# Streaming encoder layer on 8 cores: loads, turns and stores of the tail in other places, and the sample's transposes between halves of the last products

## The chip, the cores and the metric

One Trainium2 chip, all 8 cores, one program. Each core works on 4096 of the 2 x 16384 prompt rows and on one of the 8 samples. The metric is the device time in microseconds of the slowest core; times are given as the median of several runs, and the profile shows one execution of its own.

## The reference

One layer of an encoder, on a long prompt and on a short sample step with caches:

```python
u = rms_norm(h, g_in) @ w_in           # 5376 columns: qA kA vA zA qB kB vB zB gate_A gate_B
oa = band_attention(rms(qa), rms(ka), va, alibi, sink)   # 8 q heads, 2 kv heads, own chunk + 2 before
ob = band_attention(rms(qb), rms(kb), vb, rel_bias)      # 8 heads, own chunk + 8 before (chunk = 64)
branch_a = (oa * silu(za)) @ w_o_win ; branch_b = (ob * silu(zb)) @ w_o_band
h = h + (sigmoid(ga) * branch_a + sigmoid(gb) * branch_b) @ w_out
h = h + sigmoid(rms_norm(h, g_ple) @ w_ple_gate) * (p @ w_ple)
```

The sample (64 rows for each core) does the same with cached keys and values of 128 rows (mixer A) and 512 rows (mixer B) ahead of its own. Outputs are the new h of both and the last keys and values.

## The kernel before

**Tiles.** A core walks over 36 tiles of 128 rows, numbered t: 0 to 3 are rows ahead of its own part, of which only keys and values are needed, 4 to LAST = 35 are its own, and SM = 36 is the sample. The weights (bf16) stay in SBUF. For each tile TensorE computes the input projection in pieces (v, k, a, qb, qa, za, zb, g0 to g3), the scores and weighted values of the two mixers (`scores`, `pv`; A is mixer A with u = 0, 1, B is mixer B with u = 2 to 6), then ow and ob (the two branch projections), out (w_out), pg (the gate of the layer embedding) and ple.

**Order.** Everything is written out by hand: each engine has its own list of steps, and semaphores tie the lists together. An engine runs its list in order, so a step that waits holds all that stands behind it. A loop over t = 7 to 34 interleaves tile t's attention, tile t+1's input projection and tile t-1's last products. Before the loop stand the first tiles with the loading of the weights; behind it a tail is written out for t = 35 and the sample.

**Who does what.** TensorE (PE) computes products, with PSUM banks that the class `Banks` hands out: the next bank is the one given back longest ago, unless `choose` names one, and taking it means waiting for its last reader. ScalarE (ACT) does exp, tanh and squares; VectorE (DVE) norms, residual sums and gates; GpSimd (POOL) powers by -0.5, `gated` (the attention output times the gate z, which writes zs) and the loads that turn float32 into bf16. SyncE (SP) issues plain loads and stores and DMA transposes, here called turns (`turn`, L2054): `z_turn` writes the transposed zs into actT for ow and ob, `m_turn` the merged branches for out, `h_turn` the residual for pg.

**Front.** At the end of the first tiles SP turns zs of tile 6, stores y(4) and y(5) and loads x(7) and x(8) into the three buffers xb. x(8) takes the place of y(5), and `x_load` waits for that store. The first reader of x(8) is ACT's square `xs(8)` (L1015), in the iteration t = 7 behind the exp `e(7, 2)` (L1079). From it come the norms of tile 8, `norm(8, "qa")` (L1391) among them, which frees the PSUM bank that out(6) takes.

**Tail.** Around t = 35 the sample's cached keys are loaded by POOL (`ck_load(0..3)` for mixer B into skb, L2015; ckw for mixer A into ska, L2024), turned by SP (`skaT`, `skbT`) and multiplied by a gain (skaT on ACT, L1305; skbT on DVE, L1765). SP waits with one semaphore for all five loads, turns them all, stores the last rows of vbs and then turns zs of tile 35, for which pg(34) on PE must have read actT. `ow(35)` needs the first of these turns. The sample's score u = 0 needs skaT; its g0 product takes the PSUM bank of the sample's z, which DVE reads at L1758, behind ACT's tanh L1307, which stands behind L1305. The sample's last products are `s_dense` (L944), their transposes on PE `s_tr` (L955); `z_tr` (L402) transposes mbuf for tile 35. The `ss` product (L977) sums ACT's squares over partition pairs. DVE copies transposes to SBUF with `s_at` (L1724) and `at` (L1545); `s_zb` (L1730) writes the sample's gated values.

## Time and profile before

| | us |
|---|---|
| median of the runs | 1190.78 |
| lowest, highest of 3 | 1189.01, 1241.65 |
| the profiled execution, its own time | 1192.0 |
| its span on the slowest core (core 3) | 1190.5 |
| its spans on the other cores | 1181.2 to 1186.4 |
| busy in core 3: TensorE, VectorE, ScalarE, GpSimd | 96%, 61%, 53%, 39% |

The span runs from the first to the last instruction of a core; 1.5 us of the execution's time lie around it. The times of rows are microseconds from the start of a core's span. L followed by a number is a line of the kernel before. Matmul records overlap slightly, since they are pipelined. A product is recorded as psmm or pst after the PSUM tensor that it writes.

### The profile page before, as it was taken

The numbers are of one execution on the slowest core, as the hardware profiler recorded it, in microseconds if no ns is written. First come the engines' busy times: TensorE is split into PE (matmuls) and PEld (weight loads), VectorE is DVE, ScalarE is ACT, GpSimd is POOL, SyncE is SP. The second block draws the span as 40 slices with busy tenths as digits, with TensorE's granted clock in tenths as the row PEclk, the third lists the DMA queues.
The fourth block names the chain that finished last, engine by engine and source line by source line (L and its number), as shares of the span: only waits on it lengthen the run. The fifth ranks groups of instructions, "written<-read, shape, count | busy, mean of one in ns | idle before, by whom it ended". The sixth has DMA issues, their size and how long they took to land.

```text
span 1190.5 us, 24047 instructions; the slowest of 8 cores (1181.2 to 1190.5 us)
## 1 busy us (share of the span) xinstructions
PE 1146.0 (96%) x8216; PEld 558.7 (47%) x8216; DVE 726.2 (61%) x1492; ACT 633.4 (53%) x982; POOL 462.3 (39%) x518
## 2 busy tenths in 40 slices
PE   4989999999999999999999999999999999999977
PEld 2544444444444444444444444444444444444433
DVE  3665645666665556656665556666655567676555
ACT  3674445555545555555546555555455545555442
POOL 4743214434443334434443344334433344444340
PEclk9999999999999999999999999999999999999989
DMA  9999343333433333334333333334334323343491
GB/s 189 197 179 168 61 110 72 71 64 84 88 76 83 83 79 67 75 70 87 83 76 83 83 76 70 66 82 88 76 81 85 80 64 93 89 105 80 100 135 58
DMA packets 177894, 108.82 MB, mean 91 GB/s; under 512 B 155824, under 2 KB 161072, under 8 KB 175696
## 3 DMA queue, kind: packets, MB, share of 16 engines
q1 hardware_dynamic: 159520, 73.17, 25.8%
q0 software_dynamic: 18256, 34.12, 18.9%
q8 instruction: 69, 1.13, 0.4%
q14 instruction: 49, 0.40, 0.2%
HBM read 80.83 MB, written 21.50 MB: 86 GB/s over the span
## 4 chain that ended last, share of the span: by engine, by line
PE 86%; DMA 7%; DVE 2%; POOL 2%; issue 2%; ACT 1%; SPq 1%; ACTq 0%; POOLq 0%; DVEq 0%
PE psmm L345 35%; PE psmm L506 15%; PE pst L506 11%; PE pst L345 11%; PE pso L485 4%; DMA W_out<-w_out 4%; PE pss L442 3%; PE psmm L523 2%; POOL st L1860 1%; DMA W_in<-w_in 1%; PE pss L433 1%; DMA actT<-zs 1%; SPq L2054 1%; DMA y<-xb 1%; PE pst L442 1%
## 5 line engine op out<-in xcount | busy, mean ns | idle before, releaser
L345 PE MATMUL psmm<-W_in,xT 128*128 128x512 bf16 x1976 | 475.1, 379 | 1.6 <-DVE qkn L1391 0.9
L345 PEld LDWEIGHTS psmm<-W_in,xT 128*128 128x128 bf16 x1976 | 172.8, 98 | 190.1 <-issue 12.3
L1082 ACT ACTIVATE ET<-pss 128x1024 bf16<-128x1024 f32 x157 | 160.4, 1021 | 127.9 <-PE pss L442 125.9
L1860 POOL TENSOR_TENSOR st<-st,mhalf 128x8 f32<-128x8 f32 (+1 forms) x137 | 192.3, 1409 | 42.2 <-DVE st L1370 39.2
L345 PE MATMUL pst<-W_in,xT 128*128 128x512 bf16 (+1 forms) x800 | 168.0, 348 | 0.8 <-DVE xT L1350 0.5
L1871 POOL TENSOR_TENSOR zs<-ont,zs 128x256 bf16<-128x256 f32 x126 | 83.9, 666 | 191.3 <-DVE ont L1466 191.2
L1100 ACT ACTIVATE tg<-psmm,st 128x512 bf16<-128x512 f32 x94 | 64.6, 687 | 155.9 <-PE psmm L345 155.9
L1440 DVE TENSOR_TENSOR ET<-ET,tabAs 128x1024 bf16<-128x1024 bf16 x64 | 44.3, 692 | 136.4 <-ACT ET L1082 136.4
L506 PE MATMUL psmm<-W_out,actT 128*128 128x512 bf16 x496 | 114.0, 381 | 1.6 <-DVE qkn L1391 1.4
L506 PE MATMUL pst<-W_pg,actT 128*128 128x512 bf16 x496 | 112.9, 379 | 1.1 <-DVE actT L1545 0.5
L1528 DVE SCALAR_TENSOR_TENSOR psmm<-t1t,psmm 128x512 f32<-128x512 f32 x63 | 41.1, 692 | 99.8 <-PE psmm L523 99.8
L345 PEld LDWEIGHTS pst<-W_in,xT 128*128 128x128 bf16 x800 | 71.0, 98 | 51.2 <-issue 1.5
L1851 POOL TENSOR_TENSOR st<-st,mhalf 128x2 f32<-128x2 f32 x37 | 27.3, 738 | 157.2 <-DVE st L1355 157.1
L1117 ACT ACTIVATE t1t<-pst,stq 128x512 f32<-128x512 f32 x62 | 42.5, 686 | 79.9 <-PE pst L506 79.9
L1440 DVE TENSOR_TENSOR ET<-ET,tabBs 128x1024 bf16<-128x1024 bf16 x64 | 46.5, 727 | 62.1 <-ACT ET L1082 61.0
L1366 DVE TENSOR_REDUCE st<-scr 128x8 f32<-128x512 f32 (+1 forms) x137 | 79.3, 579 | 6.5 <-ACT scr L1025 6.5
L485 PEld LDWEIGHTS pso<-vb,ET 128*128 128x128 bf16 x1280 | 60.4, 98 | 38.5 <-issue 2.2
L506 PEld LDWEIGHTS psmm<-W_out,actT 128*128 128x128 bf16 x496 | 47.9, 98 | 60.7 <-DVE qkn L1391 8.5
L506 PEld LDWEIGHTS pst<-W_pg,actT 128*128 128x128 bf16 x496 | 48.2, 98 | 59.3 <-issue 1.0
L1466 DVE SCALAR_TENSOR_TENSOR ont<-pso,st,stq 128x256 f32<-128x256 f32 (+1 forms) x130 | 62.9, 484 | 4.8 <-DVE stq L1462 0.3
L1370 DVE TENSOR_SCALAR st<-st 128x8 f32<-128x8 f32 (+1 forms) x137 | 62.9, 459 | 4.9
L485 PE MATMUL pso<-vb,ET 128*128 128x65 bf16 x1280 | 65.3, 194 | 0.4 <-DVE ET L1440 0.3
(268 smaller groups left out, 1571.4 us busy)
## 6 DMA issues: line engine op xcount, KB each, us to landing
y<-xb SPq DMA_DIRECT2D x32, 512.0 KB, 3.1
xb<-xm SPq DMA_DIRECT2D x29, 512.0 KB, 4.1
W_in<-w_in POOLq DMA_DIRECT2D x9, 1024.0 KB, 34.1
xT<-xmT POOLq DMA_DIRECT2D x28, 256.0 KB, 4.5
W_out<-xh POOLq DMA_DIRECT2D x4, 512.0 KB, 9.1
pT<-pmT POOLq DMA_DIRECT2D x32, 64.0 KB, 2.7
W_out<-w_out POOLq DMA_DIRECT2D x2, 1024.0 KB, 44.0
W_pg<-w_pg POOLq DMA_DIRECT2D x2, 1024.0 KB, 35.5
```

The source lines that it names most:

```text
L345: i = pe.matmul(bank[:, 0:w], xa[:, c * 128:(c + 1) * 128], W_in[ri][:, c, :], start=(c == 0), stop=(c == 7))
L442: i = pe.matmul(ps[:, hh * 512 + hq * 128:hh * 512 + (hq + 1) * 128], kbT[rows, slot_b(kt), cs], qbT[par][rows, cs], start=True, stop=True)
L485: i = pe.matmul(ps_o[:, hq * 65:(hq + 1) * 65], E[:, hh * 512 + hq * 128:hh * 512 + (hq + 1) * 128], v_ap, start=(u == first and hq == 0), ...
L506: i = pe.matmul(bank[:], actT[:, (k0 + c) * 128:(k0 + c + 1) * 128], Wt[:, c, nb * 512:(nb + 1) * 512], start=(c == 0), stop=(c == kc - 1))
L1082: act.activation(out=E[:], in_=s_bank(t, u), func=AF.Exp)._wait_ge(m_sc, g).then_inc(a_e, 1)
L1100: act.activation(out=tg[t % 2][:, i * 512:(i + 1) * 512], in_=ps_mm[bank_of[f"g{i}", t]][:], func=AF.Tanh, scale=rxh_of(t))._wait_ge(mm["g ...
L1366: dve.tensor_reduce(out=a_, in_=v3(scr[scr_of[nm, t]][:, 0:64 * nh], 64), axis=AX.X, op=ALU.add)._wait_ge(sqd, n_(t)).then_inc(d_rd, 1)
L1370: dve.tensor_scalar(out=a_, in0=a_, scalar1=st[:, st_of(t) + 55:st_of(t) + 56], scalar2=None, op0=ALU.add)._wait_ge(d_rd, rd_n[0]).then_in ...
L1440: dve.tensor_tensor(out=E[:], in0=E[:], in1=tab[:, rel * 1024:(rel + 1) * 1024], op=ALU.mult)._wait_ge(a_e, nsc(t, u)).then_inc(d_em, 1)
L1466: dve.scalar_tensor_tensor(out=v3(ont_of(t, j)[ps, :], 64), in0=o3[:, :, 0:64], scalar=st[ps, st_of(t) + 56:st_of(t) + 57], in1=rd.unsquee ...
L1860: pool.tensor_tensor(out=st[:, o + 26 + c:o + 26 + c + nh], in0=st[:, o + c:o + c + nh], in1=mhalf[:, 0:nh], op=ALU.pow)._wait_ge(rdy, n_( ...
L1871: pool.tensor_tensor(out=z_ap, in0=on3, in1=z_ap, op=ALU.mult)._wait_ge(d_on, npv(t, j)).then_inc(p_zs, 1)
```

## The change

- **SP, front:** y_store(4) and x_load(7) stand ahead of the turns of zs(6), and y_store(5) ahead of the second one.
- **Load of ckw:** POOL issues it ahead of cached-key loads 2 and 3, with a semaphore of its own. SP turns ska as soon as that load is there, and waits for the other four after it.
- **Gain of skaT:** from ACT to DVE, ahead of the sample's z.
- **SP, tail:** the two turns of zs(35) stand ahead of the store of vbs.
- **PE, last products:** the second half of out(35, 1) stands behind the transpose of the sample's zs; the first transpose of mbuf stands between the sample's ow and ob.
- **Banks:** named ones for the last transpose, the ss product and the two last products of the sample.
- **ACT and DVE:** tanh `tp(35, 0)` ahead of the sample's square; the copy `s_at(8)` ahead of `x1(35, 1)`.

```diff
@@ -797,7 +798,7 @@
                 for_a = u < 2
                 if u == 0:
                     pe.wait_ge(a_qa, 5)
-                    pe.wait_ge(a_ska, 1)
+                    pe.wait_ge(d_ska, 1)
                 if u == 1:
                     pe.wait_ge(a_ka, na(SM))
                 if u == 2:
@@ -932,7 +933,6 @@
             dense(t, "out", 1, 0, 4)
             s_pv("B", 1, [2, 3, 4, 5, 6])
             dense(t, "out", 0, 4, 8, hi_there(t, 1))
-            dense(t, "out", 1, 4, 8)
 
 
             def s_dense(nm, Wt, lhs, kc, done_n, let_go, *ready):
@@ -957,9 +957,10 @@
                 banks.ended(("st", n_))
 
             s_tr(8, zs[SM % 2], (d_zsm, 2), (p_zs, npz(SM, 1)))
+            dense(t, "out", 1, 4, 8)
             s_dense("ow", W_ow, lambda c: sA[:, c * 128:c * 128 + 64], 4, 1, (d_ow, n2(SM, 0)), (d_at, 8))
+            z_tr(9, ("th", t, 0), mbuf, 0, (a_hc, nq(t)))
             s_dense("ob", W_ob, lambda c: sA[:, c * 128 + 64:c * 128 + 128], 4, 1, (d_ob, n2(SM, 0)))
-            z_tr(9, ("th", t, 0), mbuf, 0, (a_hc, nq(t)))
             z_tr(9, ("th", t, 1), mbuf, 1, (d_hc, nq(t)))
             dense(t, "pg", 0, 0, 4, (a_at, 8))
             dense(t, "pg", 1, 0, 4)
@@ -970,11 +971,14 @@
                     (d_at, 10))
             dense(t, "pg", 1, 4, 8)
             ple(t)
+            banks.choose(bank_of["out", SM])
             s_tr(11, sM[:, 512:1024], (a_hc, nq(SM)))
+            banks.choose(bank_of["st", 11], bank_of["pg", t, 0], bank_of["pg", t, 1])
             bank = take(("ss", SM), (d_hs, nq(SM)))
             pe.wait_ge(a_hs, nq(SM))
             pe.wait_ge(d_m2, 3)
             pe.matmul(bank[:, 0:1], pairm, stq[:, 10:11], start=True, stop=True).then_inc(m_ss, 1)
+            banks.ended(("ss", SM))
             s_dense("pg", W_pg, lambda c: sA[:, (c % 4) * 128 + (c // 4) * 64:(c % 4) * 128 + (c // 4) * 64 + 64], 8, 1,
                     (a_tp, n2(SM, 0)), (d_at, 11))
             s_dense("pl", W_pl, lambda c: pT[SM % 2][:, c * 128:c * 128 + 64], 2, 1, (d_x2, n2(SM, 0)),
@@ -1302,7 +1306,6 @@
             e(t, 6)
             q_out(SM, "qb"); q_out(SM, "qa")
             kb_out(SM); ka_out(SM)
-            act.mul(skaT, skaT, gcol[:, 0:1])._wait_ge(tr_ska, 16).then_inc(a_ska, 1)
             buf = take(("za", SM), (d_z, nz(SM, 0)))
             act.activation(out=buf[:], in_=ps_mm[bank_of["z", SM]][:], func=AF.Tanh, scale=rxh_of(SM))._wait_ge(
                 mm["z"], nz(SM, 0)).then_inc(a_tz, 1)
@@ -1320,9 +1323,10 @@
             at(9, ("th", t, 0), 16, (mm["out"], n2(t, 1)))
             Xs = xball[:, SM % 3, 0:512]
             act.copy(sM[:, 512:1024], Xs)._wait_ge(d_x1, n2(SM, 0)).then_inc(a_hc, 1)
+            tp(t, 0)
             act.activation(out=sT[:, 0:256].bitcast(BF16), in_=Xs, func=AF.Square, accum_out=stq[:, 10:11])._wait_ge(
                 d_ob, n2(SM, 0)).then_inc(a_hs, 1)
-            tp(t, 0); tp(t, 1)
+            tp(t, 1)
             act.wait_ge(p_rh, nq(SM))
             act.activation(out=sT[:, 0:512], in_=ps_mm[bank_of["pg", SM]][:], func=AF.Tanh, scale=stq[:, 11:12])._wait_ge(
                 mm["pg"], n2(SM, 0)).then_inc(a_tp, 1)
@@ -1753,6 +1757,8 @@
             v_keep(SM)
             em(t, 3)
             on(t, 2)
+            dve.tensor_scalar(out=skaT, in0=skaT, scalar1=gcol[:, 0:1], scalar2=None, op0=ALU.mult)._wait_ge(
+                tr_ska, 16).then_inc(d_ska, 1)
             dve.wait_ge(tr_lo, 16 * ntr(SM - 2, 0))
             dve.wait_ge(tr_hi, 16 * ntr(SM - 2, 0))
             dve.scalar_tensor_tensor(out=zs[SM % 2][:, 0:512], in0=scr[scr_of["za", SM]][:], scalar=1.0,
@@ -1777,8 +1783,9 @@
                                   op=ALU.add).then_inc(d_m2, 1)
             on(SM, 2, slice(64, 128)); s_zb(2)
             on(SM, 3, slice(64, 128)); s_zb(3)
-            x1(t, 0); x1(t, 1)
+            x1(t, 0)
             s_at(8, 15, 0)
+            x1(t, 1)
             h_cast(t)
             h_sum(t)
             at(9, ("th", t, 1), 17, (mm["out"], n2(t, 1)))
@@ -2017,11 +2024,11 @@
             ck_load(0); ck_load(1)
             rs(SM, "qa")
             rs(SM, "k")
+            pool.wait_ge(mm["qa"], nq(SM))
+            pool.dma_start(out=ska, in_=ckw[:, :]).then_inc(ld_cka, 16)
             ck_load(2); ck_load(3)
             gated(t, 1)
             rs(SM, "a")
-            pool.wait_ge(mm["qa"], nq(SM))
-            pool.dma_start(out=ska, in_=ckw[:, :]).then_inc(ld_ck, 16)
             pool.memset(svb[:, :, :, 64:65].rearrange("p s h e -> p (s h) e"), 1.0).then_inc(p_con, 1)
             pool.memset(sva[:, :, 64:65], 1.0).then_inc(p_con, 1)
             pool.wait_ge(p_con, 5)
@@ -2095,10 +2102,11 @@
                 sp.dma_start(out=xball[:, t % 3, :], in_=src).then_inc(ld_x[t % 3], 16)
 
             sp.dma_start(out=cons[:], in_=consd).then_inc(ld_cons, 16)
+            y_store(4); x_load(7)
             z_turn(6, 0)
-            y_store(4); x_load(7)
+            y_store(5)
             z_turn(6, 1)
-            y_store(5); x_load(8)
+            x_load(8)
 
             for t in range(7, LAST):
                 n = t + 1
@@ -2129,14 +2137,15 @@
             sp.wait_ge(a_xs, nkv(SM))
             sp.dma_start(out=xball[:, SM % 3, 0:512], in_=xsp).then_inc(ld_xsp, 16)
             h_turn(t - 1, 0); h_turn(t - 1, 1)
-            sp.wait_ge(ld_ck, 16 * 5)
+            sp.wait_ge(ld_cka, 16)
             turn(skaT, ska, tr_ska)
+            sp.wait_ge(ld_ck, 16 * 4)
             for i in range(4):
                 turn(skbT[:, i * 512:(i + 1) * 512], skb[:, i * 512:(i + 1) * 512], tr_sk)
+            z_turn(t, 0)
+            z_turn(t, 1)
             sp.wait_ge(d_vf, 5)
             sp.dma_start(out=vbs[448:512, :], in_=vf_of(SM)[0:64, :]).then_inc(st_kvv, 16)
-            z_turn(t, 0)
-            z_turn(t, 1)
             y_store(t - 1)
             sp.wait_ge(p_kf, 5)
             sp.dma_start(out=kbs[448:512, :], in_=kf_of(SM)[0:64, :]).then_inc(st_kv, 16)
```

The names of the semaphores change with it: `ld_cka` is new, and `d_ska` takes the place of `a_ska`.

## Rows read from the trace of the kernel before

**Rows 1.** Cores: span and mean granted TensorE clock.

```profile
core 0: 1186.4 us, clock 0.996
...
core 3: 1190.5 us, clock 0.995
```

**Rows 2.** Windows, core 3: stretch, length, busy time by engine, PEclk, DMA share, GB/s.

```profile
300.00:1060.00 760.00, 759.35 (x5396) 368.00 (x5394) 475.07 (x977) 416.33 (x631) 296.88 (x320) 1.00 0.37 80
...
1150.00:1160.00 10.00, 6.66 (x49) 3.13 (x50) 3.83 (x10) 1.67 (x4) 0.66 (x1) 0.66 1.70 205
```

**Rows 3.** Timeline of TensorE, core 3, front: start, length, group, [idle before <-releaser].

```profile
173.02 1.89 PE L506 MATMUL psmm<-W_ob,actT 128*128 128x512 bf16 x8
...
182.88 2.76 PE L506 MATMUL psmm<-W_out,actT 128*128 128x512 bf16 x12 [1.43 <-DVE qkn L1391]
```

**Rows 4.** Timeline of ScalarE, core 3, front.

```profile
176.70 1.11 ACT L1079 ACTIVATE ET<-pss,cons_s 128x1024 bf16<-128x1024 f32 x1 [3.34 <-PE pss L442]
177.75 1.06 ACT L1015 ACTIVATE scr<-xb 128x1024 bf16<-128x1024 f32 x1
```

**Rows 5.** Timeline of SyncE's issues, core 3, front.

```profile
168.57 0.53 SPq L2090 DMA_DIRECT2D y<-xb  x1
172.57 0.34 SPq L2095 DMA_DIRECT2D xb<-xm  x1
```

**Rows 6.** Timeline of VectorE, core 3, front.

```profile
164.71 0.69 DVE L1533 SCALAR_TENSOR_TENSOR xb<-psmm,xb 128x512 f32<-128x512 f32 x1
```

**Rows 7.** Timeline of TensorE, core 0, front and tail.

```profile
181.76 5.30 PE L506 MATMUL psmm<-W_out,actT 128*128 128x512 bf16 x12 [3.37 <-DVE qkn L1391]
...
1151.62 1.02 PE L506 MATMUL pst<-W_ow,actT 128*128 128x512 bf16 x4 [0.64 <-DMA actT<-zs]
```

**Rows 8.** Timeline of ScalarE, core 0, front.

```profile
176.63 1.06 ACT L1015 ACTIVATE scr<-xb 128x1024 bf16<-128x1024 f32 x1 [1.88 <-DMA xb<-xm]
```

**Rows 9.** Chain of waits, core 3, tail: start, length, what.

```profile
1136.55 4.16 DMA W_in<-ckw
...
1147.87 5.34 DMA actT<-zs
```

**Rows 10.** Waits of SyncE, core 3, from 1100: total us, times, longest.

```profile
SPq L2132 <- DMA W_in<-ckw: 3.8, 1, 3.8
```

**Rows 11.** Timeline of SyncE's issues, core 3, tail.

```profile
1140.78 6.27 SPq L2054 DMA_TRANSPOSE W_in<-W_in  x5
```

**Rows 12.** Timeline of GpSimd, core 3, tail.

```profile
1129.82 3.27 POOL L1860 TENSOR_TENSOR st<-st,mhalf 128x8 f32<-128x8 f32 x2 [0.54 <-DVE st L1370]
```

**Rows 13.** Line 2054, all turns from 1120; DMA issues from 1100 (last: median to landing).

```profile
DMA to landing us min/median/max: 2.5/4.7/5.9
...
W_in<-ckb POOLq DMA_DIRECT2D x4, 128.0 KB, 3.6
...
actT<-mbuf SPq DMA_TRANSPOSE x6, 2.6
```

**Rows 14.** Timeline of ScalarE, core 3, tail.

```profile
1145.51 0.40 ACT L1305 ACTIVATE W_in<-W_in,cons_s 128x128 bf16<-128x128 bf16 x1 [5.56 <-DMA W_in<-W_in]
```

**Rows 15.** Timeline of TensorE, core 3, tail.

```profile
1144.70 0.59 PE L523 MATMUL pst<-W_pl,pT 128*128 128x512 bf16 x2
...
1146.05 0.29 PE L822 MATMUL pss<-qaT,W_in 64*128 64x256 bf16 x2 [0.33 <-ACT W_in L1305]
1147.45 1.92 PE L790 MATMUL psmm<-W_in,xT 128*64 128x512 bf16 x16 [1.12 <-DVE zs L1758]
...
1153.34 1.86 PE L506 MATMUL pst<-W_ow,actT 128*128 128x512 bf16 x4 [3.75 <-DMA actT<-zs]
...
1170.99 1.05 PE L944 MATMUL pst<-W_ow,W_in 128*64 128x512 bf16 x8 [0.98 <-DVE W_in L1724]
...
1182.03 0.38 PE L955 MATMUL pst<-identb,W_in 128*128 128x128 bf16 x4 [1.00 <-ACT t1t L1117]
```

**Rows 16.** Timeline of VectorE, core 3, tail.

```profile
1168.73 0.42 DVE L1730 TENSOR_TENSOR zs<-ont,zs 64x256 bf16<-64x256 f32 x1
```

More of the change, by code:

```diff
@@ L199, in build @@
     ld_ow, ld_ob, ld_out, ld_pl = sem("ld_ow"), sem("ld_ob"), sem("ld_out"), sem("ld_pl")
+    ld_cka = sem("ld_cka")
     ld_pg = [sem(f"ld_pg{i}") for i in range(2)]
@@ L215, in build @@
                                                sem("a_tp"), sem("a_at"))
-    a_tab, a_sink, a_ska, d_skb = sem("a_tab"), sem("a_sink"), sem("a_ska"), sem("d_skb")
+    a_tab, a_sink, d_ska, d_skb = sem("a_tab"), sem("a_sink"), sem("d_ska"), sem("d_skb")
     d_con, d_xc, d_xT, d_xs = sem("d_con"), sem("d_xc"), sem("d_xT"), sem("d_xs")
```

## Prediction, made before the change was run

> **What bounds the kernel now.** Read the cores first. All eight run the same program, and the metric is the slowest, here core 3, 4.1 us behind core 0 [rows 1]. A gain counts only as far as it shortens core 3, and until another core becomes the last. Then the windows of core 3: from 300 to 1060 us TensorE is busy for 759.35 of 760 us at full clock [rows 2]. The change leaves that stretch alone, so all it can move is idle time of TensorE, and half-clock time behind it, in two places: around 180 us, and in the last 50 us. From 1150 to 1160 us the granted clock averages 0.66 [rows 2]. The timeline of TensorE with the wait before each group then names each stop, and the chain of waits and the queues say what ended it.
>
> **Place one, the loads of x.** SyncE's order was turn zs(6) low half, y(4), x(7), turn high half, y(5), x(8). It becomes y(4), x(7), turn low, y(5), turn high, x(8). In core 3 the store of y(5) went out at 168.57 and x(8) followed at 172.57, when the store had landed, 4.0 us later [rows 5]. VectorE had finished that y at 164.71 + 0.69 = 165.40 [rows 6], so the store can go at about 165.4, the high turn right behind it, and x(8) at 169.4 or a little later: 3.2 us sooner. The first reader of x(8) is ScalarE's square at L1015. In core 3 it began at 177.75, but the exp ahead of it on ScalarE ran from 176.70 for 1.11 us, to 177.81 within the pipeline's overlap [rows 4]. The load was not what core 3 waited for, except by a hair. TensorE's stop there, 1.43 us before out(6) at 182.88 [rows 3], stays whole. In core 0 the same square waited 1.88 us for the load [rows 8], TensorE stopped for 3.37 us, and the 12 products behind the stop took 5.30 us, where core 3's 12 took 2.76 [rows 3, 7]. There the edit gives back 1.88 us and up to 2.54 us of clock, some 4.4 us. So this part is worth **nothing on core 3** and about 4.4 us on a core that is not last.
>
> The high turn now stands behind y(5) in SyncE's queue. It goes at about 166, and who waits for it is ob(6) at 173.02 [rows 3]: a cover of 7 us against the 2.5 to 5.9 us that turns take to land [rows 13]. Zero. x(7) moves to some 15 us earlier, into a time with little on the queues, and its reader comes later: zero.
>
> **Place two, the cached keys.** The chain in the tail goes: load of ckw, 4.16 us; five turns; store of vbs; turn of zs, 5.34 us; ow(t) on TensorE [rows 9]. SyncE stood 3.8 us for ckw [rows 10], which GpSimd had queued behind cached-key loads 2 and 3, a gating and a power. Its five turns took 6.27 us from 1140.78 [rows 11], and the zs turn, for which pg(t-1) had made room at 1144.70 when ple began [rows 15], could go only at 1147.87.
>
> After the change ckw is issued when the two powers end, 1129.82 + 3.27 = 1133.09 [rows 12]. Its wait for mm qa was satisfied long before. Landing at 1133.1 + 4.2 = 1137.3, it lets the first turn go 3.5 us sooner; loads 2 and 3, queued behind its issue, come about 0.6 us later: issued by 1134.9, at 3.6 us each [rows 13] they are there by 1138.5. The four other turns, at 6.27 / 5 = 1.25 us each, end by 1143.6. SyncE is then free before 1144.70, and the zs turn goes at 1144.8, some 3 us sooner, with the vbs store behind it, which nobody waits for until the end.
>
> The gain on skaT moves from ScalarE (0.40 us, begun at 1145.51 after 5.56 us of waiting [rows 14]) to VectorE. I price it at 0.40 us; ends 0.3 and 0.7. Queued behind it on VectorE are z(SM) and on(t,3); for these wait the g0 products (z's bank), the gating of zs and so the second zs turn. It must wait for the ska turn: issued 1137.3, landing 2.5 to 5.9 us later [rows 13], so 1139.8 to 1143.2. z is then done by 1144.3 at the latest, ahead of the g0 products, which can't start before 1146. ScalarE's tanh no longer stands behind that wait. Cost zero with 1.7 us of cover; beyond the cover each microsecond costs one.
>
> So TensorE's waits of 0.33 us (skaT), 1.12 us (z) and 3.75 us (zs turn) [rows 15] are at stake, 5.20 us. Without them ow(t) starts at 1153.34 - 5.20 = 1148.14. Is the zs turn there by then? A turn landed in 2.5 to 5.9 us, the mbuf turns, issued with nothing ahead of them, in 2.6 [rows 13], so at 1147.4 to 1150.7. I take 3.3 us, nearer to the low end because the queue ahead is now empty for a microsecond: 1148.1, just in time. At core 3's own 5.34 us [rows 9] 2.0 us of idle would stay.
>
> Here a rule of the Trainium skill can be weighed (DMA: Bandwidth & Descriptors, section "Queues, rings and completion order"): each DMA engine takes the descriptors of a ring in ring order, so a turn also pays for what was queued ahead of it on SyncE. By it the 5.34 us contain the tails of five turns and a store, and most of them go. What the row can't tell apart is the share of the values' loads, which run on GpSimd's own queue and stay beside the turn.
>
> **The clock.** From ow(t) to the end core 3 took 1190.5 - 1153.34 = 37.2 us, core 0, after a wait of only 0.64 us, 1186.4 - 1151.62 = 34.8 us [rows 1, 7, 15]. The work is the same; the difference of 2.4 us is the half clock behind the 3.75 us stop (1.2 instead of 2.4 GHz, seen as 0.66 on average [rows 2]). Core 3's 1.43 us stop at 182.88 was followed by full speed, core 0's 3.37 us stop by half [rows 3, 7]. With at most 2.0 us left I take the whole 2.4 us back.
>
> **Place three, the last products.** First stop: 0.98 us before the sample's ow at 1170.99, for the copy of transposed zs [rows 15]. That transpose now stands ahead of the second half of out(t,1). It needs zs, done at 1168.73 + 0.42 = 1169.15 [rows 16], 0.4 us after out(t,0) ends, so TensorE idles 0.4 us, and then the 0.86 us of products hide the copy, which also goes ahead of x1(t,1). Net 0.55 us sooner. Moving the transpose of mbuf between the sample's ow and ob costs nothing and lets the actT copies follow earlier; x1(t,1), the cast and ScalarE's square come 0.6 us later, under the same products. The 0.55 us stays. Second: 1.00 us before the transpose at 1182.03, whose bank a tanh had to free [rows 15]. With the bank of the sample's out it goes at once. But the one-column product needs ScalarE's square, now behind one tanh of 0.6 us, and the last sums on VectorE start only after that product; so of 1.00 us I take 0.5. Place three is 1.05 us; ends 0 and the two stops whole, 2.0.
>
> **Sum on core 3:** 5.20 + 2.4 + 1.05 = 8.65, so a span of 1190.5 - 8.65 = 1181.85. Core 0 would end at 1186.4 - 4.4 - 1.05 = 1180.9 without any gain in place two, so core 3 stays last, if narrowly. The profiled execution took 1192.0 us, 1.5 above its span and 1.2 above the median 1190.78. The forecast is 1192.0 - 8.65 - 1.2 = 1182.2 us as a median.
>
> **The rivals.** (a) The zs turn is as slow as it was, 5.34 us or more, held by the values' loads and not by what SyncE queued. Then 2.0 us of idle stay: 1184.2; with a stop long enough to lower the clock again, 1186.6. For it: this core had the slow one. Against: core 0 waited 0.64 us only. (b) Core 3's lag is chance and in the timed runs the last core is like core 0, with 4.4 us in place one and something in place two. The gain is then 5.4 to 9 us, and the levelled cores end near 1180. (c) The early ska turn is no use: VectorE, standing for it, passes its delay to z, on(t,3) and the second zs turn. It decides beyond 1.7 us of cover; at a landing of 8 us instead of 5.9 it costs 0.4 us, at the 3 us that were to be won the end is at 1187 to 1189. (d) Slower: the turns of keys and zs and the values' loads now crowd into fewer microseconds, and the zs turn is served last. The balance is nought when ow(t) starts at 1190.5 - 34.8 + 1.05 - 2.4 = 1154.35, a landing 9.5 us after issue; at 12 us the kernel takes 1193. The longest landing of a turn here is 5.9 us [rows 13]. (e) The edits do nothing since SyncE is held by something I overlook ahead of the turn: 1190.
>
> **How the numbers follow.** Forecast, 1180.5 to 1184: 0.55. (a) 0.2. (b) 0.12. (c) 0.05. (d) 0.03. (e) 0.05. The range is 1179 to 1187: it takes in (a) and (b), and the ends of the unknown costs, 1 us more in place three below and 4.4 us of turn and clock above. A change of 2%, 24 us, is about what a measurement of this kernel can tell from none; no case comes near it: within 2% 0.98, faster 0.01, slower 0.01.
>
> **What would show it.** On core 3: out(6) still stops for 1.4 us, and on the other cores the stop falls from above 3 to 1.4 with full-speed products behind it. The ska turn is issued near 1137, the zs turn right at the end of pg(t-1). TensorE goes from ple to ow(t) with under 0.5 us idle in all and the clock stays at 1.0 after it. The stop before the sample's ow is gone, one of 0.4 us stands before the transpose. The prediction is wrong if the zs turn lands over 5 us after issue, if VectorE stands for the ska turn past 1144, or if another core is last by over 2 us.

## The result, and the profile after

| | before | after |
|---|---|---|
| median of 6 runs, us | 1190.02 | 1183.62 |
| lowest, us | 1188.54 | 1182.83 |
| profiled execution, its own time, us | 1192.0 | 1183.25 |
| its span on the slowest core, us | 1190.5 (core 3) | 1181.7 (core 4) |
| its spans on the other cores, us | 1181.2 to 1186.4 | 1178.7 to 1181.5 |

The ratio is 0.994, with a 95% interval of 0.9923 to 0.9956: 5 to 9 us less. Runs in which a die was disturbed are left out of the ratio; the medians are of all runs.

The cores first. They now end within 3 us of each other, and core 3, the last before [rows 1], is in their middle:

```profile
core 0: 1180.3 us, clock 1.000
...
core 3: 1180.4 us, clock 0.999
core 4: 1181.7 us, clock 0.997
```

The windows of core 4, in the columns of [rows 2]. The long middle is what it was, but for the 0.65 us in which core 3 stood in it before (more on that below); the last window has TensorE busy for 9.03 us instead of 6.66, at full speed instead of 0.66:

```profile
300.00:1060.00 760.00, 760.00 (x5399) 368.42 (x5398) 475.94 (x978) 415.60 (x631) 297.98 (x320) 1.00 0.36 80
1150.00:1160.00 10.00, 9.03 (x119) 4.93 (x116) 6.63 (x18) 3.50 (x6) 1.32 (x2) 1.00 1.23 224
```

**Front.** SyncE's issues on core 4, which answer to [rows 5]. x(8) goes out 3.2 us after the store of y(5), with a turn between them:

```profile
165.16 0.35 SPq L2097 DMA_DIRECT2D y<-xb  x1
165.67 1.26 SPq L2061 DMA_TRANSPOSE actT<-zs  x1
168.35 0.34 SPq L2102 DMA_DIRECT2D xb<-xm  x1
```

ScalarE on core 4, as [rows 4] showed it for core 3: the square stands directly behind the exp, which waits for scores.

```profile
176.39 1.11 ACT L1083 ACTIVATE ET<-pss,cons_s 128x1024 bf16<-128x1024 f32 x1 [3.34 <-PE pss L443]
177.40 1.05 ACT L1019 ACTIVATE scr<-xb 128x1024 bf16<-128x1024 f32 x1
```

TensorE on core 0, to be read against [rows 7]: the stop falls from 3.37 to 1.38 us and the 12 products from 5.30 to 2.76. All eight cores have this 1.38.

```profile
180.55 2.76 PE L507 MATMUL psmm<-W_out,actT 128*128 128x512 bf16 x12 [1.38 <-DVE qkn L1395]
```

**Tail.** Core 4, GpSimd, then SyncE, then VectorE: the load of ckw, the key turns (against [rows 11]), the zs turns and the vbs store behind them, the gain on the turned key, and z of the sample.

```profile
1131.92 0.59 POOL L2028 DMA_DIRECT2D W_in<-ckw  x1
```

```profile
1135.84 6.42 SPq L2061 DMA_TRANSPOSE W_in<-W_in  x5
1143.95 2.53 SPq L2061 DMA_TRANSPOSE actT<-zs  x2
1146.59 0.56 SPq L2148 DMA_DIRECT2D vbs<-W_in  x1
```

```profile
1139.32 0.24 DVE L1760 TENSOR_SCALAR W_in<-W_in,cons_s 128x128 bf16<-128x128 bf16 x1
1140.40 0.69 DVE L1764 SCALAR_TENSOR_TENSOR zs<-scr,psmm 128x512 bf16<-128x512 f32 x1 [0.84 <-ACT scr L1310]
```

TensorE on core 4, which answers to [rows 15]. Of the waits of 0.33 and 1.12 us nothing is left, of the 3.75 us 0.27. The wait of 0.72 us for cached values is new. The stop before the sample's ow is gone, 0.49 us stand before the transpose, none before the last transpose, 0.82 us before the one-column product.

```profile
1143.66 0.59 PE L524 MATMUL pst<-W_pl,pT 128*128 128x512 bf16 x2
...
1144.62 0.28 PE L823 MATMUL pss<-qaT,W_in 64*128 64x256 bf16 x2
1144.83 1.92 PE L791 MATMUL psmm<-W_in,xT 128*64 128x512 bf16 x16
...
1147.23 1.02 PE L507 MATMUL pst<-W_ow,actT 128*128 128x512 bf16 x4 [0.27 <-DMA actT<-zs]
...
1154.94 0.41 PE L856 MATMUL pso<-W_in,ET 128*64 128x65 bf16 x8 [0.72 <-DMA W_in<-cvb]
...
1161.41 0.38 PE L955 MATMUL pst<-identb,zs 128*128 128x128 bf16 x4 [0.49 <-DVE zs L1734]
...
1162.59 1.05 PE L944 MATMUL pst<-W_ow,W_in 128*64 128x512 bf16 x8
...
1172.67 0.39 PE L955 MATMUL psmm<-identb,W_in 128*128 128x128 bf16 x4
1173.88 0.35 PE L980 MATMUL psmm<-stq,W_in 128*128 128x1 f32 x2 [0.82 <-ACT W_in L1327]
```

Core 4 is the best of the eight before ow(35). The waits there are 0.27 to 1.74 us; the longest is core 3's, whose turn was issued at 1141.86 and landed 4.6 us later (3.1 on core 4, the shortest):

```profile
1146.61 1.02 PE L507 MATMUL pst<-W_ow,actT 128*128 128x512 bf16 x4 [1.74 <-DMA actT<-zs]
```

**Three pieces of a span.** To compare cores of different executions I cut each span at two groups of TensorE that every core has: ob(6) in the front ([rows 3]) and the last group of 20 products pso<-vb,ET in the tail, ahead of pg(34). The first piece, up to ob(6), is the loading of the weights and the first tiles (the lag); the second, 967 us, holds place one; the third is the tail. In us, from the timelines of TensorE:

| core | to ob(6) | ob(6) to tail | tail | span |
|---|---|---|---|---|
| before, median of 8 | 170.13 | 969.96 | 44.22 | 1185.0 |
| before, core 0 | 169.95 | 971.59 | 44.86 | 1186.4 |
| before, core 3 (last) | 173.02 | 967.60 | 49.88 | 1190.5 |
| after, median of 8 | 170.91 | 966.87 | 42.34 | 1180.4 |
| after, core 3 | 170.65 | 966.83 | 42.92 | 1180.4 |
| after, core 4 (last) | 172.70 | 966.88 | 42.12 | 1181.7 |

From the last core before to the last after: lag -0.32, middle -0.72, tail -7.76, together -8.8 us. For the median core: -3.1 in the middle and -1.9 in the tail, with a lag that is 0.8 longer.

**What the new order did to the turn itself.** On seven of the eight cores before, the first zs turn landed 2.6 to 2.8 us after issue; only core 3's took 5.3. After, it lands in 3.1 to 4.6, in the median 4.05. The turn is issued 4.37 us after the group pso<-vb,ET begins, against 6.77 in the median before, so 2.4 us sooner; it then takes some 1.35 us longer to land, and the median core keeps 1.03 (9.58 to 8.55 us from that group to ow(35)). The gain of the slowest core is another: it loses the rare long landing.

### The profile page after: what moved, and what is told of

Read it like the earlier page. It is cut to its first block, busy times and chain, and to the rows that moved or that the text cites. A ratio compares the mean times of both kernels' runs of the same rounds, so it can differ in the third digit from the quotient of the medians.

```text
span 1181.7 us, 24048 instructions; the slowest of 8 cores (1178.7 to 1181.7 us)
## 1 busy us (share of the span) xinstructions
PE 1143.2 (97%) x8216; PEld 556.7 (47%) x8216; DVE 727.0 (62%) x1493; ACT 632.3 (54%) x981; POOL 463.3 (39%) x518
## 4 chain that ended last, share of the span: by engine, by line
PE 87%; DMA 5%; DVE 3%; POOL 2%; issue 2%; ACT 1%; ACTq 0%; DVEq 0%; POOLq 0%
PE psmm L346 36%; PE psmm L507 15%; PE pst L346 11%; PE pst L507 11%; PE pso L486 4%; DMA W_out<-w_out 4%; PE pss L443 3%; PE psmm L524 2%; POOL st L1867 1%; PE pss L434 1%; DMA W_in<-cvb 1%; DMA W_out<-xh 1%; PE pst L434 1%; PE pst L443 1%; DVE ET L1354 0%
```

## The experiments

Each is compared with the kernel before, run beside it on the same chip. Where no ratio stands, the time is that of one execution, as is that of the kernel before beside it (1189.86 us for experiments 3 to 5, 1193.12 for the kernel before with its values late); such times differ by some us from one execution to the next, and what those runs show they show in their traces. "Changed kernel" is the one of the change.

**1. Each part alone.** The front:

```diff
@@ kernel before, SP
-            z_turn(6, 0)
             y_store(4); x_load(7)
+            z_turn(6, 0)
+            y_store(5)
             z_turn(6, 1)
-            y_store(5); x_load(8)
+            x_load(8)
```

> The kernel before with SyncE's new order of x loads, y stores and zs turns in the front alone. Theory 1 (the loads shorten only cores whose square waited for x(8)): from ob(6) to the tail's last weighted values a median core goes from 970.0 us to 966.9, the stop before out(6) is 1.4 us on every core and full speed behind it, but a core that comes late to the front, such as core 3 of before, gains under 0.8 us; the tail keeps its median of 44.2 us. The time of the slowest core falls by 2 to 4 us, depending on which core is last. Rival (the last core is always the late one, and it gains nothing): the front distances of the other cores fall all the same, but the time is within 0.7 us of before.

Measured: 1189.45 against 1192.38 us, ratio 0.9976 (0.9958 to 0.9993). The stop before out(6) is 1.38 us on all cores, the middle piece 966.80 in the median. The tail did not keep its median of 44.2 us: it was 45.47, with the zs turn landing in 2.6 to 2.8 us on four cores and in 3.1 to 4.4 on the others. The last core was core 4, with the old tail's long wait and a tail of 48.82 us:

```profile
1151.41 1.87 PE L506 MATMUL pst<-W_ow,actT 128*128 128x512 bf16 x4 [4.84 <-DMA actT<-zs]
```

The turns (ckw's load early, gain on DVE, vbs behind the zs turns), front and last products as before:

```diff
@@ kernel before, SP (with the hunks of POOL, ACT, DVE and PE for ckw and d_ska)
-            sp.wait_ge(ld_ck, 16 * 5)
+            sp.wait_ge(ld_cka, 16)
             turn(skaT, ska, tr_ska)
+            sp.wait_ge(ld_ck, 16 * 4)
...
+            z_turn(t, 0)
+            z_turn(t, 1)
             sp.wait_ge(d_vf, 5)
             sp.dma_start(out=vbs[448:512, :], in_=vf_of(SM)[0:64, :]).then_inc(st_kvv, 16)
-            z_turn(t, 0)
-            z_turn(t, 1)
```

> The kernel before with the tail's early load and turn of ckw, the gain of skaT on VectorE and the zs turns ahead of the vbs store, and nothing else. Theory 1: the front stays at a median of 970.0 us; the way from the tail's last weighted values to ow(35) falls from 9.6 to about 8.5 us at the median, and no core has a wait of 3.7 us there with half speed behind it; ow(35) to the end stays 34.6. Time 1 to 2.5 us less. Rival (values' loads decide when the zs turn lands): the turn is issued right after pg(34), but lands 3.3 us to 4.8 us later instead of 2.8, so under half of the 3 us it is issued sooner is seen at ow(35).

Measured: 1188.62 us, ratio 0.9972 (0.996 to 0.9985). The waits before ow(35) are 0.42 to 1.16 us on all cores and no tail is longer than 43.42. The zs turn landed in 3.3 to 4.0 us, and of the sooner issue 1.3 us were seen at ow(35) (9.58 to 8.29 in the median): both are what the rival said. The middle piece was 967.74 in the median and not 970.0, with no edit there. The last core, 6 (1185.1), is now one that lost at the front: 970.79 in the middle piece, with this stop and half speed behind it (0.42 us for each product):

```profile
182.65 3.80 PE L507 MATMUL psmm<-W_out,actT 128*128 128x512 bf16 x9 [3.08 <-DVE qkn L1391]
```

The last products:

```diff
@@ kernel before, PE (with the hunks for banks, tp, s_at and the mbuf transpose)
             dense(t, "out", 0, 4, 8, hi_there(t, 1))
-            dense(t, "out", 1, 4, 8)
...
             s_tr(8, zs[SM % 2], (d_zsm, 2), (p_zs, npz(SM, 1)))
+            dense(t, "out", 1, 4, 8)
```

> The kernel before with the new order of the last products alone (transpose of zs ahead of the second half of out, transpose of mbuf between ow and ob, named banks, tanh and x1 moved). Theory 1: ow(35) to the end falls from 34.6 to 33.85 us on every core without a clock drop, all else stays; time 0.7 to 0.8 us less. Rival (the end is set by VectorE's last sums, not by the products): under 0.3 us.

Measured: 1191.22 us, ratio 0.9984 (0.9964 to 1.0004), not told apart from nothing by its time. In the trace the stretch from ow(35) to the end is 33.7 to 34.0 us on three cores, where before it was 34.6 to 34.8 on six (the same stretch of core 0 in [rows 7]). The other five cores took 34.6 to 35.9 us; four of them had waited 2.18 to 4.73 us for the zs turn, and the fifth ran its first four products of ow(35) in 1.89 us, half speed. One core again has the long wait, 4.73 us, and a tail of 49.65.

What follows: the three parts are 0.24, 0.28 and 0.16%, 0.68 together, against 0.6 for the whole. The interval of each reaches 0.15 or more to either side, so no part is seen to undo another, and for a few tenths it isn't excluded. Each alone is small in part because the metric is a maximum: with the front mended the last core is one with the slow turn, with the turns mended it is one with the long stop at the front.

**2. Is core 3's wait chance?** The kernel before once more:

> The kernel before, unchanged, for a second profile. Theory 1 (core 3's 3.75 us wait for the zs turn with half speed behind it was a rare event of that execution): no core shows over 2.5 us there, ow(35) to the end is 34.6 on all, the span of the slowest core is 2 to 4 us under 1190.5. Rival (it is what the last core usually meets, since late cores find the transfers crowded): one core again shows over 3 us and a granted clock under 1.0 behind it.

Measured: this time core 6 has it, and it is last (1187.4) although its middle piece, 967.23, is among the shortest:

```profile
1136.06 8.53 SPq L2054 DMA_TRANSPOSE W_in<-W_in  x5
1144.70 0.56 SPq L2137 DMA_DIRECT2D vbs<-W_in  x1
1145.42 2.65 SPq L2054 DMA_TRANSPOSE actT<-zs  x2
```

```profile
1150.99 1.87 PE L506 MATMUL pst<-W_ow,actT 128*128 128x512 bf16 x4 [6.29 <-DMA actT<-zs]
```

GpSimd on the same core stands 2.27 us before it can issue the last load of cached values, between the key turns and the zs turn:

```profile
1144.69 0.94 POOL L2030 DMA_DIRECT2D W_in<-cvb  x1 [2.27 <-issue]
```

What follows: which core it is changes (3, 6, 4, 4 in four profiles with the old order of turns), that one core has it does not: a wait of 3.75 to 6.29 us and a tail of 48.8 to 50.1 in each of the four. Half speed in this stretch is more common than the long wait: between 1140 and 1170 us the granted clock falls below 1 on 1, 3, 4 and 5 cores of the four profiles, here on core 5 after a wait of 2.18 us and on core 3 after one of 1.88. With the key turns early no tail exceeds 43.42 us and no core's clock falls there in any of eight profiles; the ninth is the run whose values themselves come late (experiment 3). So the prediction was right to take the slow turn as what counts, and rival (b), by which the long wait would be absent from the timed runs, finds no support in any of the four.

What the four have in common: the held-up last load of cached values was issued within 0.7 us of the zs turn. That fits the load as the cause but doesn't prove it, since other cores had it as near and their turn landed in 2.6 us (core 0 of the front's run). Experiment 3 moves the loads.

**3. What holds the zs turn: values' loads or SyncE's own queue?** In the changed kernel the first zs turn lands 3.1 to 4.6 us after issue. GpSimd loads mixer B's cached values in four parts, `cv_load(0)` to `cv_load(3)`. First, loads 1 to 3 behind the landing of that turn:

```diff
@@ changed kernel, POOL
             rh(t - 1)
-            cv_load(1)
             k_gain(SM)
-            cv_load(2)
...
             gated(t, 3)
+            pool.wait_ge(tr_lo, 16 * ntr(t, 0))
+            cv_load(1)
+            cv_load(2)
             cv_load(3)
```

> The changed kernel with GpSimd's loads of cached values 1 to 3 behind the landing of the first zs turn, instead of beside the keys' and zs turns. Theory 2 (the values' loads, on another queue but through the same DMA engines, decide how long a turn takes to land): the five key turns are issued in 6.2 us or less, the first zs turn lands 2.6 to 2.9 us after issue on every core instead of 3.3 to 4.8, and TensorE's wait before ow(35) is under 0.3 us instead of 0.3 to 1.7; the loads themselves come late, so a wait of 0 to 3 us appears before the sample's first band values. Rival (what SyncE queued ahead decides, in ring order): the landing stays at 3.3 to 4.8 us.

Measured: 1198.51 us. The turns of actT land in 2.4 to 2.5 us on every core and no core waits for one before ow(35); core 0 for all:

```profile
DMA to landing us min/median/max: 2.4/2.4/2.5
```

But the values came far later than expected. Core 2, TensorE; 10.7 to 14.8 us on the eight cores:

```profile
1167.53 0.62 PE L856 MATMUL pso<-W_in,ET 128*64 128x65 bf16 x8 [12.60 <-DMA W_in<-cvb]
```

GpSimd of that core issued loads 1 and 2 at 1148.15 and then stood 6.10 us before load 3, while SyncE's copies of cached rows to the outputs, 896 KB each, were going out (issued at 1152.40 and 1153.03):

```profile
1148.15 1.83 POOL L2037 DMA_DIRECT2D W_in<-cvb  x2 [5.85 <-DMA actT<-zs]
1156.08 0.87 POOL L2037 DMA_DIRECT2D W_in<-cvb  x1 [6.10 <-issue]
```

The half of the expectation about the turn held; the half about the values missed. I had left those copies out; that they are what held load 3 is my guess, no run separates it. The five key turns did not get shorter: 6.29 to 6.71 us against 6.36 to 6.65 in the changed kernel. Then the same edit in the kernel before, where the turns still crowd:

> The kernel before with GpSimd's loads of cached values 1 to 3 behind the landing of the first zs turn. Each profile that still had the old tail showed one core with 3.75 to 6.3 us of wait before ow(35) and half speed behind it. Theory 2 (a values' load beside the turns makes these): the five key turns take 6.3 us or less on every core instead of up to 8.5, the zs turn lands 2.9 us or sooner after issue on all eight, no core waits over 2.3 us for it; the values then come over 10 us late and the span is about 1200 us. Rival (something else of the old order, such as the five turns and the store in a row, does it): one core again shows a landing over 4.5 us.

Measured: 1206.01 us; here too the values came late, with waits of 9.2 to 14.2 us. The first zs turn lands in 2.4 to 2.5 us on seven cores and in 3.2 on one, no wait before ow(35) is over 2.1 us (1.2 to 2.07), and no core has the 4 to 6 us; that is one execution, against four of four with such a core. This is with five turns and the vbs store directly ahead of the turn. The five key turns took 6.22 to 7.57 us and not the 6.3 or less expected, so loads 1 to 3 aren't all that slows these; the 8.3 to 8.9 us that five cores show in the other runs with the old order are absent.

The other side, what SyncE queued: in the changed kernel the vbs store back ahead of the zs turns.

```diff
@@ changed kernel, SP
-            z_turn(t, 0)
-            z_turn(t, 1)
             sp.wait_ge(d_vf, 5)
             sp.dma_start(out=vbs[448:512, :], in_=vf_of(SM)[0:64, :]).then_inc(st_kvv, 16)
+            z_turn(t, 0)
+            z_turn(t, 1)
```

> The changed kernel with the 128 KB store of vbs ahead of the two zs turns again; SyncE is idle there, so the turn is still issued at the end of pg(34). Theory 2: the landing of the zs turn stays 3.3 to 4.8 us, within 0.4 us of the changed kernel at the median of the cores. Rival (ring order on SyncE's queue): the turn lands over 1 us later at the median, as it pays for the store ahead of it.

Measured: 1182.98 us, from the issue of the zs turn to ow(35) 4.27 us in the median against 4.2, and against 3.95 in the second profile of the changed kernel. The store ahead of the turn costs 0.1 us against the one and 0.3 against the other, which differ by 0.2 themselves; holding back loads 1 to 3 took 1.6 us off the landing. Of the two, the values' loads decide.

**4. Two ways on.** The values' loads earlier instead of later, all behind each other (on top of experiment 5's edit):

```diff
@@ changed kernel, POOL
-            cv_load(0)
+            cv_load(0); cv_load(1); cv_load(2)
             rh(t - 1)
-            cv_load(1)
             k_gain(SM)
-            cv_load(2)
```

> As the one before, and GpSimd's loads of cached values 1 and 2 issued back to back with load 0, ahead of a power and two gains, some 0.6 and 1.9 us sooner. Theory 2 (values' loads beside the zs turn make it land late): the turn lands under 3.8 us after issue at the median instead of 4.2, TensorE's wait before ow(35) falls by 0.3 to 0.8 us, and the span by as much. Rival (the same packets only crowd the key turns instead, or GpSimd stands longer for room for load 3 and the gating of zs is late): no gain, or up to 1 us slower.

Measured: 1184.13 us, ratio 0.9942 (0.9925 to 0.9959). From issue to ow(35) still about 4.2 us, landings 3.6 to 4.7, and no less in time than experiment 5's kernel beside it (1183.23): with loads 1 and 2 started 0.6 and 1.8 us sooner, the turn lands no sooner. Which of the three loads slows it stays open.

And work in front of the wait: the first half of the sample's g1 product ahead of ow(35).

```diff
@@ changed kernel, PE
             s_scores(1)
+            banks.choose(bank_of["pl", t - 1, 0], bank_of["pg", t - 1, 0], bank_of["pg", t - 1, 1])
+            s_pair(("g1", SM), ("g2", "g3"), 0, 4, mm["g"], (a_tg, ng(SM, 1)))
             ow(t)
...
             s_pv("A", 0, [0, 1])
-            s_pair(("g1", SM), ("g2", "g3"), 0, 4, mm["g"], (a_tg, ng(SM, 1)))
+            s_pair(("g1", SM), ("g2", "g3"), 4, 8, mm["g"])
```

> The changed kernel with the first half of the sample's second gate product (0.95 us at full clock) ahead of ow(35), under the zs turn, and its second half in the first one's old place. Theory 1 (TensorE's wait there is for the turn and can be filled): the wait falls by 0.9 us or to zero, weighted values to ow(35) grows by under 0.3 us, ow(35) to the end falls by 0.9 us; in sum 0.3 to 0.9 us less from the weighted values to the end. Rival (the product was the filler for the scores' exp later on): the same time is lost before the scores u = 5, sum within 0.2 us.

Measured: 1182.26 us. The wait is down to 0.27 to 0.53 us or gone, yet the tail is 42.23 us against 42.34. On core 0, 6.7 us behind the start of ow(35), waits turn up where before there were none:

```profile
1152.20 0.29 PE L823 MATMUL pss<-qbT,W_in 64*128 64x64 bf16 x8 [0.33 <-ACT ET L1283]
...
1153.35 0.38 PE L403 MATMUL psmm<-identb,mbuf 128*128 128x128 bf16 x4 [0.37 <-DVE mbuf L1513]
```

The product only changed places. What used to hide ScalarE's exps and the merge of tile 35 now stands ahead of ow(35). This says what the filler is worth and not what the wait is worth: in experiment 5's kernel the core with 0.45 us of wait has a tail of 41.70 us and the one with 1.45 us has 42.76, so a turn that landed sooner would be seen at the end nearly in full, as long as the values are there (core 4 after had to wait for these).

**5. The 1.38 us that all cores keep at the front.** The square of x(8) ahead of the exp e(7, 2), as in all later tiles:

```diff
@@ changed kernel, ACT (DVE and POOL in the same order)
-                if t == 7:
-                    e(t, 2)
                 xs(n)
                 sq(n, "qa"); sq(n, "a")
-                if t > 7:
-                    e(t, 2)
+                e(t, 2)
```

> The changed kernel with ScalarE's square of x(8) ahead of the exp e(7, 2), as in all later iterations, and VectorE's and GpSimd's lists to match. Theory 1 (with x(8) early, the stop of 1.38 us before out(6) is due to this order alone): the stop vanishes on all cores, ob(6) to the tail's last weighted values falls from 966.9 to about 965.5 us. Rival (x(8) is still too late for it, landing only shortly before the exp): the stop stays above 1 us on some cores, or ScalarE's exp is delayed and TensorE waits for it by as much.

Measured: 1181.52 us. On core 3 the square now waits 0.57 us for the load, and out(6) runs its 16 products without a stop:

```profile
172.53 1.06 ACT L1019 ACTIVATE scr<-xb 128x1024 bf16<-128x1024 f32 x1 [0.57 <-DMA xb<-xm]
...
175.30 1.12 ACT L1083 ACTIVATE ET<-pss,cons_s 128x1024 bf16<-128x1024 f32 x1 [0.49 <-PE pss L443]
```

```profile
179.03 3.65 PE L507 MATMUL psmm<-W_out,actT 128*128 128x512 bf16 x16
```

The middle piece is 965.36 us, 1.5 less, on all cores. Is it faster in time? Both kernels, timed together:

> The changed kernel once more, beside the two that follow. Theory 1: 0.7% under the kernel before, as timed first (0.994), between the sum of its three parts alone (0.24 + 0.28 + 0.16 = 0.68%) and 0.8%. Rival (the parts cover each other, as the last core needs only one of them): under 0.5%.

> The changed kernel with the square of x(8) ahead of exp e(7, 2), timed. Theory 1: the 1.4 us that every core lost at out(6) are gone from the time too, 1.2 to 1.6 us under the changed kernel, 0.8% to 0.9% under the kernel before. Rival (the last core, late to the front, has its x(8) late as well): no difference to the changed kernel within 0.5 us.

Measured: the changed kernel 1183.12 us, ratio 0.9944 (0.9925 to 0.9963); with the square first 1183.23 us, ratio 0.9938 (0.9922 to 0.9954). The middle piece is again 1.5 us shorter on every core (965.38 against 966.90), but in the profile its last core, 0, began ob(6) at 173.31, others at 169.5 to 171.7. Its lag comes from the loading of the weights:

```profile
117.92 1.02 PE L507 MATMUL pst<-W_out,actT 128*128 128x512 bf16 x4 [3.65 <-DMA W_out<-w_out]
```

Its span is 1181.0, the others 1177.1 to 1179.0. The lag at ob(6) differs from core to core by 3 to 5 us and anew in each execution, two to three times what is to be shown. In time the rival of the expectation came out, no difference, but not for its reason: the late core 0 had x(8) in time and its middle piece was 965.46 us like the others'. The changed kernel itself came out 0.56% under the kernel before, below the 0.7% expected and above the rival's 0.5. No version was measured to be better than the changed kernel; this one is shorter core by core.

## Why the prediction was right, and where it was off

The forecast was 1182.2 us in 1179 to 1187, within 2%; measured were 1183.62 us. The profiled execution was to take 1192.0 - 8.65 = 1183.35 and took 1183.25. The mechanism held in its main steps, but so close an agreement is luck. The last core's tail is 42.12 us and not the forecast 49.88 - 8.65 = 41.23, 0.89 us too long; 1.04 us that the prediction had at nothing, in the lag and the middle, make up for it:

| step | forecast from core 3, us | last core after (core 4), us | median of 8, us |
|---|---|---|---|
| lag and middle, change on the last core | 0 | -0.32 and -0.72 | |
| last pso<-vb group to ow(35) | 12.72 - 5.20 = 7.52 | 7.65 | 8.55 |
| ow(35) to the end | 37.16 - 2.4 - 1.05 = 33.71 | 34.47 | 33.85 |

- **Place one, nothing on core 3, 4.4 us on core 0.** Right. Core 0's middle piece fell by 971.59 - 966.90 = 4.7 us, core 3's by 0.77. The stop there hardly changed (1.43 to 1.38). The rest is one late turn far from both places, which the prediction passed over when it read 759.35 of 760 us [rows 2] and left that stretch alone; on core 3 before:

```profile
808.06 1.02 PE L506 MATMUL pst<-W_ow,actT 128*128 128x512 bf16 x4 [0.65 <-DMA actT<-zs]
```

After the change neither core 3 nor core 4 has such a wait. In experiment 1 (front) core 4 has one of 0.71 us, and a middle piece of 967.61. It comes and goes with the execution, so this part of the gain is chance. x(7) went out 20 us earlier (146.26 on core 4 against 166.80 on core 3 before), where the prediction said 15. The stop that stayed is the exp ahead of the square, as the prediction read it from [rows 4], and experiment 5 removed it by that order alone.
- **Place two, the waits of 5.20 us.** SyncE did what was forecast: key turns from 1135.84 (forecast 1137.3, on a core that reaches the tail 1.04 us later), the zs turn 0.3 us after ple began. The mis-sized term is the landing of the zs turn, taken at 3.3 us: it was 4.05 in the median (3.1 to 4.6), and 0.27 to 1.74 us of waiting stay where "under 0.5" was said. Its cause was the one of rival (a), the values' loads (experiment 3: 2.4 to 2.5 us with them out of the way on all cores after the change and on seven of eight before it), in a size between forecast and rival. The prediction took its 3.3 us between the ends of all turns' landings; the usual zs turn of before landed in 2.7 us, and being issued sooner made it slower. On core 4 it was 3.1, the quickest of the eight, and the wait of 0.72 us for values took most of that back.
- **The rule that was weighed.** The Trainium skill (DMA: Bandwidth & Descriptors, "Queues, rings and completion order") states that a DMA engine consumes descriptors in ring order. From that the prediction drew that a turn pays for what SyncE queued ahead of it. Experiment 3 doesn't show that as the larger share here: the vbs store ahead cost 0.1 to 0.3 us at most, and in the kernel before the turn landed in 2.4 to 2.5 us on seven cores behind five turns and that same store once the values' loads were held back. The order in a ring itself no run here tests.
- **The clock, 2.4 us.** Right. No core shows half speed behind ow(35), where the longest wait is now 1.74 us; core 3's stretch from there to the end is 33.79 us. In experiment 2 three cores had half speed in that stretch and not only the last, so the new order spares it to more cores than the forecast counted.
- **Place three, 1.05 us.** 0.75 us in the median (ow(35) to the end: 34.6 to 33.85). The idle 0.4 before the transpose was 0.49. Of the second stop's 1.00 us, 0.5 was to stay, as a wait for ScalarE's square; 0.82 stayed on all eight cores, and this is the term that was mis-sized. The new wait of 0.72 us for cached values, on core 4 alone, wasn't forecast.
- **"Core 3 stays last".** Wrong: core 4 is last. Which core is last in the new kernel is decided mostly by the lag at ob(6): here 172.70 for core 4, 169.60 to 172.11 for the others. Rival (b) was right in that the position is chance and wrong in that the long wait is: with the old tail one core had it in each of four profiles.
- **The gain on VectorE.** 0.24 us instead of 0.40, with no wait for the ska turn in front of it; z at 1140.40, well ahead of need. Rival (c) falls, and so do (d) and (e).
- **From the span to the median.** I took 1.2 us off because the profiled execution of before stood that far above its median. The one of after stands 0.4 below. The two offsets differ by 1.6 us, and that accounts for the 1.4 us between forecast and median. The first belonged to that one execution, and did not carry over to the new kernel.

## What to carry to other kernels

On several cores the time is a maximum over independent delays: cut each core's span into the same pieces before pricing an edit, for a delay that some core has in every execution counts nearly whole, while one that all but the last core have counts only once the first is gone. A transfer issued sooner may land slower, if it moves in beside others: price its landing at the new time and not as it was. A wait for a DMA may be set by another engine's loads and not by its own queue; to find out, move those loads away, even if the kernel gets slower. Moving a product in front of a wait gains nothing when that product was the cover of a wait further on.

## What the runs showed of the hardware

- **Turns beside casting loads.** A DMA transpose of zs landed in 2.4 to 2.5 us on all eight cores with loads 1 to 3 of the cached values held back, and in 3.1 to 4.6 with them in their place; in the kernel before, where it is issued later behind them, in 2.6 to 2.8 on seven cores, and 5.3 to 5.4 at worst (core 3 before, core 6 in experiment 2). The same loads land in a median of 6.1 us on core 4 after. Five key turns took 6.2 to 8.9 us over all runs, and 6.2 to 7.6 with loads 1 to 3 held back.
- **GpSimd stands to issue a load.** Before the fourth 128 KB load of cached values it stood, in the rows shown here, for 2.27 to 6.10 us with nothing that the profile shows as its reason. Core 4 after:

```profile
1147.00 1.02 POOL L2037 DMA_DIRECT2D W_in<-cvb  x1 [3.53 <-issue]
```

- **The clock behind a stop.** The length of the stop alone doesn't tell what follows it. Behind 3.27 us on core 2 before, 12 products took 2.76 us, full speed; behind 2.18 us on core 5 of experiment 2, four took 1.76 and the next four 1.91, half speed, while in that same profile the clock stayed at 1.00 on four cores that had waited 2.27 to 2.40 us:

```profile
182.75 2.76 PE L506 MATMUL psmm<-W_out,actT 128*128 128x512 bf16 x12 [3.27 <-DVE qkn L1391]
```

```profile
1145.42 1.76 PE L506 MATMUL pst<-W_ow,actT 128*128 128x512 bf16 x4 [2.18 <-DMA actT<-zs]
1146.97 1.91 PE L506 MATMUL psmm<-W_ow,actT 128*128 128x512 bf16 x4
```
